# Cross attention's slots in another order, and a feed-forward over two weight groups at once, in a decoder trunk on eight cores

## The diff under test

Cross attention's slots. On PE s_bcast moves to the end of the slot and serves the next one; s_ctx and ssum come forward; the sums for n2 and n3 are spread over other slots. On DVE normalise and s_scores come first, and hmid is spread over slots h = 1 to 3. On ACT the copies for s_bcast come last, the squares after inverse, and root2 and root3 a slot earlier. n2 of block 2 is squared before the loop.

Feed-forward. The groups are taken in 4 pairs. `up(p, b, g)` is as before for one group of the pair; `down(p, b)` runs 8 tiles of 8 matmuls over both groups, so DVE adds half as many tiles. Blocks are four of 452 tokens and one of 256. The order on PE is up of a step (pair, block) and then down of the step before it; `a2` holds two steps. Weights have 8 slots of 1 MB, and the loads have another order.

End. ny(b-1) lies between the two halves of a later step's up, ny(3) inside the last down; a second buffer `sq4b` serves the last block. y is shared: DVE writes channels 0 to 4, POOL multiplies channels 5 to 7 and ACT applies their gains. y is laid out block by block, so each store reads and writes runs of 4 channels times n tokens.

Blocks, steps and buffers.

```diff
-FB = [(0, 413), (413, 413), (826, 413), (1239, 413), (1652, 412)]
+FB = [(0, 452), (452, 452), (904, 452), (1356, 452), (1808, 256)]
+NP = NG // 2
+STEPS = [(p, b) for p in range(NP) for b in range(len(FB))]
...
-        a2 = row([(f"a2_{i}", [128, 4, TT], BF16) for i in range(2)], 150528)
-        slots = [204640, 100864, 109056, 84480, 92672, 68096, 76288]
-        NSLOT = len(slots)
+        a2 = row([(f"a2_{i}", [128, 8, 452], BF16) for i in range(2)], 150528)
+        slots = [204640, 100864, 109056, 68096, 76288, 84480, 175104, 92672]
...
+        yH = [at(f"yH{i}", [128, 4, 452], F32, slots[i]) for i in range(4)]
+        yL = [at(f"yL{i}", [128, 4, 256], F32, slots[i]) for i in range(2)]
+
+        def y_tile(b, c):
+            return (yL[c // 4] if b == 4 else yH[b % 2 * 2 + c // 4])[:, c % 4, :]
```

```diff
+            take(("n2", 2), nring)
+            sums(("n2", 2), sq2, NB, (0, 1))
+            s_bcast(0)
             for b in range(4):
                 for h in range(4):
                     it = 4 * b + h
-                    s_bcast(it)
                     if b + 1 < 4:
                         s2(b + 1, h)
-                    if h < 2 and b + 2 < 4:
-                        if h == 0:
-                            take(("n2", b + 2), nring)
-                        sums(("n2", b + 2), sq2, NB, (2 * h, 2 * h + 1))
                     if it >= 1:
                         s_sums(it - 1)
+                    if h == 0 and b + 2 < 4:
+                        sums(("n2", b + 2), sq2, NB, (2, 3))
+                    if h == 1 and b >= 1:
+                        take(("n3", b - 1), nring)
+                        sums(("n3", b - 1), sq2, NB, (0, 1))
+                    if h == 2 and b >= 1:
+                        sums(("n3", b - 1), sq2, NB, (2, 3))
+                    if h == 3 and b + 3 < 4:
+                        take(("n2", b + 3), nring)
+                        sums(("n2", b + 3), sq2, NB, (0, 1))
+                    if it >= 1:
+                        s_ctx(it - 1)
+                    out(b, 2 * h)
+                    if b + 1 < 4:
+                        ssum(b + 1, h)
                     if it >= 2:
                         s_sel(it - 2)
-                    out(b, 2 * h)
-                    if h >= 2 and b >= 1:
-                        if h == 2:
-                            take(("n3", b - 1), nring)
-                        sums(("n3", b - 1), sq2, NB, (2 * h - 4, 2 * h - 3))
                     out(b, 2 * h + 1)
-                    if it >= 1:
-                        s_ctx(it - 1)
-                    if b + 1 < 4:
-                        ssum(b + 1, h)
+                    if it + 1 < NS:
+                        s_bcast(it + 1)
```

```diff
+            def down(p_, b, of=range(8)):
+                n_ = FB[b][1]
+                s0 = p_ % 2 * 4 + 2
+                p.wait_ge(*S.at(f"w_ffn{s0}", 4 * p_ + 2))
+                p.wait_ge(*S.at(f"w_ffn{s0 + 1}", 4 * p_ + 3))
+                p.wait_ge(*S.at("a2", (p_, b, 7)))
+                act_ = a2[(5 * p_ + b) % 2]
+                for ct in of:
+                    key = ("dn", p_, b, ct)
                     ps = take(key)
-                    mms(ps[:, 0:n_], [w[:, k, ct * 128:(ct + 1) * 128] for k in range(4)], [a2[fg % 2][:, k, t0:t0 + n_] for k in range(4)]).then_inc(*S.inc("ps_full", key))
+                    mms(ps[:, 0:n_], [wdn_s[s0 + k // 4][:, k % 4, ct * 128:(ct + 1) * 128] for k in range(8)], [act_[:, k, 0:n_] for k in range(8)]).then_inc(
+                        *S.inc("ps_full", key))
...
-            up(0, 0)
+            up(0, 0, 0)
             s_sel(NS - 1)
             take(("n3", 3), nring)
             sums(("n3", 3), sq2, NB, range(4))
-            up(0, 1)
+            up(0, 0, 1)
             s_om()
-            up(0, 2)
+            up(0, 1, 0)
             s_nf()
-            up(0, 3)
-            up(0, 4)
-            for fg in range(NG):
-                for b in range(5):
-                    if fg + 1 < NG:
-                        up(fg + 1, b)
-                for b in range(5):
-                    down(fg, b)
-                    if fg == NG - 1 and b >= 1:
-                        ny(b - 1)
+            up(0, 1, 1)
+            down(0, 0)
+            for i, (p_, b) in enumerate(STEPS[1:-1]):
+                p2, b2 = STEPS[i + 2]
+                up(p2, b2, 0)
+                if p_ == NP - 1 and b >= 1:
+                    ny(b - 1)
+                up(p2, b2, 1)
+                down(p_, b)
+            down(NP - 1, 4, range(0, 6))
+            ny(3)
+            down(NP - 1, 4, range(6, 8))
             ny(4)
```

```diff
+            sqr2(("n2", 2), 2 * NB, (2, 3))
+            s_bcast(0)
             for b in range(4):
                 for h in range(4):
                     it = 4 * b + h
-                    if h < 2 and b + 2 < 4:
-                        sqr2(("n2", b + 2), (b + 2) * NB, (2 * h, 2 * h + 1))
...
-                    s_bcast(it)
                     if b + 1 < 4:
                         exps(b + 1, h)
-                    if h == 1 and b + 2 < 4:
-                        root2(b + 2)
                     if it >= 1:
                         s_ctx(it - 1)
-                    if h == 3 and b >= 1:
-                        root3(b - 1)
                     if b + 1 < 4:
                         inverse(b + 1, h)
+                    if h == 0 and b + 2 < 4:
+                        root2(b + 2)
+                    if h == 0 and b >= 1:
+                        a.wait_ge(*S.at("ps_out_dve", ("out", b - 1, 7)))
+                        sqr2(("n3", b - 1), (b - 1) * NB, (0, 1))
+                    if h == 1 and b >= 1:
+                        sqr2(("n3", b - 1), (b - 1) * NB, (2, 3))
+                    if h == 2 and b >= 1:
+                        root3(b - 1)
+                    if h == 2 and b + 3 < 4:
+                        sqr2(("n2", b + 3), (b + 3) * NB, (0, 1))
+                    if h == 3 and b + 3 < 4:
+                        sqr2(("n2", b + 3), (b + 3) * NB, (2, 3))
                     s_exp(it)
+                    if it + 1 < NS:
+                        s_bcast(it + 1)
```

```diff
-                    if it >= 1:
-                        s_sums(it - 1)
                     if hh == 0:
                         normalise(b, 3)
                     elif b + 1 < 4:
                         normalise(b + 1, hh - 1)
+                    if b + 2 < 4 and hh == 3:
+                        hmid(b + 2, range(6, 8))
+                    s_scores(it)
+                    if it >= 1:
+                        s_sums(it - 1)
                     add_out(b, 2 * hh)
+                    if b + 2 < 4 and hh in (1, 2):
+                        hmid(b + 2, range(3 * hh - 3, 3 * hh))
                     add_out(b, 2 * hh + 1)
```

```diff
-            ffn_load(1)
-            ffn_load(2)
+            ffn_load(0, 1)
+            ffn_load(0, 2)
             g_.wait_ge(*S.at("ps_full", ("out", 3, 7)))
-            ffn_load(5)
-            ffn_load(6)
+            ffn_load(0, 3)
+            ffn_load(1, 0)
+            g_.wait_ge(*S.at("ps_full", ("sctx", NS - 1, 1)))
+            ffn_load(1, 2)
             g_.wait_ge(*S.at("ps_full", "som"))
-            ffn_load(3)
-            ffn_load(4)
-            for i in range(NSLOT, 2 * NG):
-                k = i - NSLOT
-                g_.wait_ge(*S.at("ps_full", ("up", k // 2, 4, 3) if k % 2 == 0 else ("dn", k // 2, 4, 7)))
-                ffn_load(i)
+            ffn_load(1, 1)
+            ffn_load(1, 3)
+            for p_ in range(2, NP):
+                for j in range(4):
+                    g_.wait_ge(*S.at("ps_full", ("up", p_ - 2, 4, 4 * j + 3) if j < 2 else ("dn", p_ - 2, 4, 7)))
+                    ffn_load(p_, j)
+            for b in range(5):
+                y_scale(b)
```

```diff
+            def y_gain(b):
+                n_ = FB[b][1]
+                for c in range(5, 8):
+                    a.wait_ge(*S.at("y_scaled", (b, c)))
+                    i = act(y_tile(b, c)[:, 0:n_], y_tile(b, c)[:, 0:n_], AF.Copy, scale=gn[:, 4, c:c + 1])
+                i.then_inc(*S.inc("y_gained", b))
```

More of the change, by code:

```diff
@@ L803, in ny @@
                     for c in range(4):
-                        i = e.matmul(ps[:, 0:n_], lhsT=ones_bf[:], rhs=sq4[:, half * 4 + c, 0:n_], start=half == 0 and c == 0, stop=half == 1 and c == 3)
+                        i = e.matmul(ps[:, 0:n_], lhsT=ones_bf[:], rhs=sq4[b][:, half * 4 + c, 0:n_], start=half == 0 and c == 0, stop=half == 1 and c == 3)
                 i.then_inc(*S.inc("ps_full", ("ny", b)))
@@ L1129, in act_program @@
                     root2(1)
+                    a.wait_ge(*S.at("ps_out_dve", ("wo", 5, 3)))
+                    sqr2(("n2", 2), 2 * NB, (0, 1))
                 if h:
@@ L1191, in act_program @@
             e.copy(out=ctxTs[:], in_=psT[:, 0:128].rearrange("p (c s) -> p c s", c=8)).then_inc(*S.inc("ctxTs", 0))
[L1192 removed]
+            up(0, 0, 1)
             a.wait_ge(*S.at("ps_out_dve", "som"))
```

(21 more changed lines are left out.)

152 lines of the change are left out of this document (74 added, 78 removed).

## The computation

```
x  = x + concat(pooling mixer, gated linear attention) @ w_out
hm = rmsnorm(x);  qm = hm @ w_qm               # 4 heads of 256
p  = softmax(qm . mem_k / 16)                  # over 256 memory tokens
x  = x + (p . mem_v) @ w_om
hf = rmsnorm(x);  a = relu(hf @ w_up)          # 1024 -> 4096
x  = x + (a * a) @ w_down                      # 4096 -> 1024
y  = rmsnorm(x)
```

## Baseline

| what | value |
|---|---|
| runs, median (lowest to highest) | 1080.49 us (1078.1 to 1096.05), 3 runs |
| the profiled execution's own time | 1076.53 us |
| its span on the slowest core (core 3) | 1075.0 us; all cores 1069.1 to 1075.0 us |
| busy, share of the span | PE 87%, PEld 50%, DVE 48%, ACT 42%, POOL 16% |
| mean granted TensorE clock of the eight cores | 0.932 to 0.941 of full |

### One profiled run, no edit

One profiled execution on the slowest core, in us unless ns is written; L12 is line 12 of the kernel. 1 busy time (PEld: TensorE's weight loads), 2 busy tenths in 40 slices (PEclk: granted clock), 3 DMA queues, 4 the chain that ended last, 5 costly groups with the idle time before them and its releaser, 6 DMA issues.

```text
span 1075.0 us, 17630 instructions; the slowest of 8 cores (1069.1 to 1075.0 us)
## 1 busy us (share of the span) xinstructions
PE 933.7 (87%) x5911; PEld 540.9 (50%) x5911; DVE 519.8 (48%) x1140; ACT 456.1 (42%) x804; POOL 174.7 (16%) x231
## 2 busy tenths in 40 slices
PE   2468899989896889788878799999999999999982
PEld 1355677767574333333323455555555555555541
DVE  3244446575665436464464407071625343443875
ACT  2254445634353435563536470615252433434142
POOL 2156246545752000000000000000000000000000
PEclk9788899998896989898889899999999999999996
DMA  8658623301108425453656720404040400000068
GB/s 171 159 111 122 162 52 68 139 11 51 60 22 152 89 79 157 118 131 108 174 137 98 138 40 2 79 1 80 1 79 2 79 1 1 2 1 2 1 124 192
DMA packets 31735, 85.78 MB, mean 80 GB/s; under 512 B 4224, under 2 KB 17824, under 8 KB 26656
## 3 DMA queue, kind: packets, MB, share of 16 engines
q0 software_dynamic: 9280, 42.03, 23.0%
q1 hardware_dynamic: 22368, 42.63, 13.1%
HBM read 113.34 MB, written 13.34 MB: 118 GB/s over the span
## 4 chain that ended last, share of the span: by engine, by line
PE 77%; DVE 7%; issue 5%; DMA 4%; ACT 4%; POOL 1%; DVEq 0%; ACTq 0%; POOLq 0%; SPq 0%
PE ps L350 72%; DMA xT<-xp 4%; ACT sq L839 1%; DVE yT L1226 1%; PE ps L644 1%; PE ps L804 1%; DVE junk L1226 1%; POOL rst L1589 1%; DMA mk_p<-stg 1%; DVE hT L1226 1%; ACT ez L839 1%; ACT rst L839 1%; PE ps L686 1%; DVE hm L1226 0%; DVE cum L1246 0%
## 5 line engine op out<-in xcount | busy, mean ns | idle before, releaser
L1538 DVE TENSOR_TENSOR xT<-ps,xT 128x413 f32<-128x413 f32 (+1 forms) x320 | 185.8, 587 | 239.4 <-PE ps L350 206.4
L350 PE MATMUL ps<-a,wdn 128*128 128x413 bf16 (+1 forms) x1280 | 228.8, 340 | 7.4 <-DVE xT L1538 7.4
L350 PE MATMUL ps<-hfT,wup 128*128 128x413 bf16 (+1 forms) x1280 | 228.8, 341 | 6.0 <-DVE hfT L1226 6.0
L350 PEld LDWEIGHTS ps<-a,wdn 128*128 128x128 bf16 x1280 | 125.4, 98 | 108.5 <-issue 10.5
L350 PEld LDWEIGHTS ps<-hfT,wup 128*128 128x128 bf16 x1280 | 125.7, 98 | 107.7 <-issue 10.2
L839 ACT ACTIVATE rr<-ps 128x413 f32<-128x413 f32 (+1 forms) x160 | 82.6, 516 | 215.3 <-PE ps L350 215.3
L839 ACT ACTIVATE a<-rr 128x413 bf16<-128x413 f32 (+1 forms) x160 | 87.8, 549 | 14.9 <-ACT rr L839 0.4
L839 ACT ACTIVATE sq<-xT 128x1024 bf16<-128x1024 f32 (+3 forms) x50 | 62.3, 1285 | 47.3 <-DVE xT L1538 33.6
L350 PE MATMUL ps<-hm,A 128*128 128x512 bf16 x256 | 64.5, 411 | 8.9 <-DVE hm L1226 8.9
L350 PE MATMUL ps<-ex,B 128*128 128x512 bf16 x256 | 64.6, 406 | 4.1 <-DVE ex L1431 4.1
L1438 DVE TENSOR_TENSOR xT<-ps,xT 128x512 f32<-128x512 f32 x32 | 22.1, 691 | 57.2 <-PE ps L350 57.2
(11 more groups left out here) (204 smaller groups left out, 1173.3 us busy)
## 6 DMA issues: line engine op xcount, KB each, us to landing
Kt<-ck SPq DMA_DIRECT2D x16, 1024.0 KB, 6.8
xT<-xp SPq DMA_DIRECT2D x8, 1024.0 KB, 9.0
Vb<-cv POOLq DMA_DIRECT2D x16, 512.0 KB, 6.2
wup<-w_up POOLq DMA_DIRECT2D x8, 1024.0 KB, 10.7
wdn<-w_down POOLq DMA_DIRECT2D x8, 1024.0 KB, 13.1
y_p<-yT SPq DMA_DIRECT2D x8, 826.0 KB, 8.3
wout<-w_out POOLq DMA_DIRECT2D x1, 2048.0 KB, 17.5
xT<-w_km POOLq DMA_DIRECT2D x1, 2048.0 KB, 29.2
```

What stands on the lines that cost most here:

```text
L350: i = e.matmul(out, lhsT=lhs[k], rhs=rhs[k], start=k == 0, stop=k == len(lhs) - 1)
L1538: e.tensor_tensor(out=xv, in0=ps[:, 0:n_], in1=xv, op=ALU.add).then_inc(*S.inc("ps_out_dve", ("dn", fg, b, ct)))
```

## Forecast, written ahead of the run

PE bounds the kernel (77% of the last chain): first up at 541.9, body 459.9, end 16 give a span of 1017.8; 1019.3 for the profiled execution, 1021.7 with a 2.4 cold start, 1026 for the median; range 1014 to 1036.

## Measured

Over four runs of each on the same chip the changed kernel has a median of 1022.02 us (1014.41 to 1025.28), the kernel before 1087.39 (1078.1 to 1096.05). The profiled execution took 1021.04 us, and its slowest core, core 5, has a span of 1019.1 us. The prediction had a span of 1017.8, 1021.7 for such an execution with a cold start in it, and 1026 for the median.

A forecast was written before the change was run, and what follows sets the result against it.

The forecast's parts named there:

- The first rival: Cross attention: ACT's chain sets the pace, 12 us in blocks 0 to 2: 1038, or 1044 with block 3; chance 0.14.
- the chain the prediction named: Block 3: ACT's cx waits for a reciprocal behind DVE's scores; 7.6 us in slots 12 and 13, 29.9 us in all.
- The upper bound, the old pace: Block 3: the old slot spacing unchanged would give 46 us, against 29.9 expected.
- the third rival: Start of feed-forward: second up waits for weights landing after 27.5 us instead of 10.5; total 1042, chance 0.08.
- the waits around the sums for n3: Feed-forward body: PE's waits around these sums, a term of 2.9 us in the 459.9.
- The fourth rival: Feed-forward: PE waits for a2 at 19 hand-overs, 3.6 us each, 68 us: 1094; decides from 54 us; chance 0.04.
- DVE's y(3) (3.1 us): End, behind the last down: DVE's share of y for block 3 takes 3.1 us.
- y 2.0: End: DVE's y of the last, 256 wide block takes 2.0 us, finishing at 8.5 us.
- POOL's part: End: POOL's multiplications for y, priced near 0.6 us each from 651 ns for 271 columns.
- bounds of 13 to 20: End: range in us for the stretch behind the last down, forecast at 16.
- The cold start that I could not place: Block 3 or the second up: one stretch at the lower clock after idle time, 2.4 us added to the sum.
- the addition of 4.0 for the median over the profiled execution: Sum: the earlier median, 1080.49, lay 4.0 us above its profiled execution, so 1021.7 became 1026.

The follow-up runs named there:

- the kernel with down at once: Changed kernel with each down issued right behind the up that makes its input, from the third step on; feed-forward 490.5 us, fastest of five executions 1066.6 us.
- the slots alone: Kernel before with only the new order of cross attention on PE, ACT and DVE; cross attention 150.3 us, fastest of four executions 1056.85 us.
- hmid where it was: Changed kernel with DVE's hmid put back behind the scores and adds of slots 2 and 3 of a block; cross attention 160.0 and 160.1 us.

## Looking back

### Why the prediction came out

**Cross attention: right.** Blocks 0 to 2 took 118.9 us for 120.5, by errors that partly cancel: the seven slots with sums take 1.04 us more than the others, 7.3 for 6.0; a slot without sums is 9.47 and not 9.54, and the first two slots, with little or nothing of a sample row before them to finish, are 2.1 shorter. The first rival (ACT's chain) did not come: its chain, near PE's slot, stayed inside it. Block 3 took 31.4 for 29.9, by the chain the prediction named, with a cold start in it. Core 2, which lacks the cold start, shows the chain itself: PE starts the sums that follow s_exp(12) to (15) at 8.5, 16.0, 22.8 and 28.7 us, where the prediction has s_exp done at 8.5, 16.1, 23.0 and 28.5, and the first up comes at 30.2. The upper bound, the old pace, is what the scores behind the adds bring back.

**The start of the feed-forward: right, with thin cover.** First up at 541.07 for 541.9, second up 10.2 us after it for 11.1, slot 1 in time by 3.4 us for 3, no wait for `hfT`. Moving the load one place down the queue uses up that cover, so the third rival's mechanism is real and its condition was not met. The Trainium skill (DMA: Bandwidth & Descriptors, Issuing engines are not separate DMA queues) says that DMAs started by ScalarE, SyncE or GpSimd end on the same 16 DMA engines and interleave. No run here sets loads of several engines against each other; those within POOL's queue came one after the other, at 10.7 and 16.6 us, and that order decided.

**The body: right in sum.** 459.9 us as forecast, from the first up to the end of the last down; of its terms the waits around the sums for n3 took 1.6 us for 2.9. The 452 and 256 wide tiles gave as little as said, and the adds nothing. The fourth rival's mechanism costs 1.7 us a hand-over when it is put in, not 3.6; even then it would have ended at about 31 us, not 68, and under the 54 from which it decides.

**The end: two terms too small, one too large.** The step "DVE's y(3) (3.1 us)" was mis-sized: it took 5.81. The 3.1 was five times the price of an instruction alone, from a block of the earlier trace rows in which DVE had y to itself (4.55/8 = 0.57), and the change puts POOL's part beside it. At 1.16 us each that is 2.7 us, all on the path, since the last adds are behind it. The step "y 2.0" of the last block has the same fault: 3.56 us. POOL's part too was priced alone, near 0.6 each, and took 2.45/3 = 0.82. DVE's last y thus ended 13.4 us behind the last down and not 8.5. What follows took 4.8 us where the sum has 7.5: it set three stores behind the last gain, and the first of them could start 1.6 us earlier, when y(3)'s gains were done. Measured 18.2 for 16, inside the bounds of 13 to 20, and nearer than its terms.

**The cold start that I could not place: it came, smaller.** 2.4 us were added for one in block 3 or the second up. It is in slot 13 of block 3 and costs 1.2 us, by core 2, which lacks it.

**The sum.** The first up was 0.8 us early with that cold start already in it, the body as said, the end 2.2 late, and the 2.4 were in addition: 1021.04 for 1021.7. Errors of opposite sign cancel here; that the total is better than its terms is luck. The rest of the way from 1026 to 1022.02 is the addition of 4.0 for the median over the profiled execution, which was 1.0 this time.

### What to carry to other kernels

Where PE waits in a pipeline of several engines, look at what the releasing engine had queued ahead of the operation that PE needs: here three positions in DVE's queue (hmid, scores, sums) were worth 9.7, 20.9 and 4.5 us without an instruction removed. Price a wait of PE together with the slower clock that may follow it, and look in the windows whether it does. Before an elementwise step is shared between DVE and POOL at the end of the path, measure DVE's part beside POOL's; here DVE alone was quicker.

### What the runs showed of the hardware

**DVE beside POOL.** A y instruction of 452 columns takes DVE 0.61 us alone and 5.81/5 = 1.16 while POOL works on the same block; of 256 columns, 3.25/8 = 0.41 and 3.56/5 = 0.71. The Trainium skill (GPSIMD Engine Reference, 8. Key points) says that GpSimd and VectorE share their SBUF interfaces and contend when a VectorE instruction has two inputs in SBUF, as y's has. The trace agrees; what POOL's three instructions cost DVE is 5.81 - 5 x 0.61 = 2.8 us, or 0.9 each.

**What follows an idle PE.** Waits of 3.17, 3.47 and 3.90 us were each followed by matmuls at the lower clock. A wait of 1.74 us in slot 13, after a slot with a wait of 0.61, was on seven cores and not on the eighth, and eighteen of up to 1.8 us between long runs of matmuls were not, at 1.00 throughout. The length of the wait alone does not tell it.

**A lower clock on groups of cores.** Windows of one execution (the kernel with down at once), 420 to 440 us, first core 1, then core 2:

```profile
420.00:440.00 20.00, 20.00 (x89) 7.05 (x89) 7.21 (x24) 11.04 (x18) 1.06 (x2) 0.81 0.63 158
```

```profile
420.00:440.00 20.00, 20.00 (x105) 7.77 (x104) 10.56 (x40) 13.48 (x23) 0.54 (x2) 1.00 0.58 156
```

PE is busy throughout on both, does 89 matmuls on one and 105 on the other, and the granted clock is 0.81 and 1.00. In cross attention it was lower on cores 0, 1, 6 and 7 in this run, on cores 2 and 3 in another (the slots alone) and on six cores in a third (hmid where it was). It is not bound to cross attention: from 100 to 200 us, in the mixer, it was 0.81 on cores 4 and 5 of the second, on cores 2 to 7 of the third, and on cores 0 to 3 in the run with twice as many adds. In every traced execution the body of the feed-forward ran at 1.00 on all eight cores, though PE is busiest there. Two executions of the kernel with blocks of 413 that have no trace took 1148.6 and 1165.36 us, with a mean clock of 0.80 to 0.83 on cores 4 to 7 and on cores 0 to 3; so there it must have lasted far longer. Why these cores and these stretches is open.

**The end before depended on the arrival.** In the kernel before, the core that reached cross attention at 378.4 us needed 28.0 us after its last down, the one at 390.9 only 21.7; in the changed kernel all cores need 18.4 to 18.6. Stores landed 6.3 to 9.1 us after issue before, by core, and 3.6 after. The old layout in the changed kernel gave at most 21.0, so layout alone is not the whole of it; what the rest is stays open.
